# Two transformer blocks on one core: activation buffers at other phases of 128 bytes, first loads in smaller pieces, and the last down projection and norm by token

## The chip, the core and the metric

The kernel runs on one NeuronCore of a Trainium2 chip. The metric is the device time of one execution in microseconds (us). The core has five engines that run their own instruction streams: TensorE (PE in the profile, with its weight loads as PEld), VectorE (DVE), ScalarE (ACT), GpSimd (POOL) and SyncE (SP, which here issues the stream of loads). They wait for each other through semaphores. TensorE multiplies a stationary operand of 128x128, loaded before, with a moving operand of up to 512 columns, and adds into PSUM (8 banks of 512 float32 per partition). All other data stands in SBUF, 128 partitions wide.

## The reference, cut to what matters

The input x is 256 tokens of 1024 features, float32. Two blocks follow each other, each with a branch mixer, cross attention over 256 memory rows, and a feed-forward part; the first block's feed-forward part is a mixture of 16 experts. The change touches the very start, every product that reads the buffers that it moves, and the end, which is this:

```
def rmsnorm_2(x, g):
    xf = x.astype(jnp.float32)
    y = xf * lax.rsqrt(jnp.mean(xf * xf, axis=-1, keepdims=True) + EPS)
    return (y * g.astype(jnp.float32)).astype(x.dtype)

def conv_ffn(h, w_up, conv_w, conv_b, w_down):      # w_up 1024 x 5632, w_down 2816 x 1024
    u = h @ w_up
    ...                                             # three taps along the tokens, per feature
    gate, val = jnp.split(acc, 2, axis=-1)
    return (jax.nn.silu(gate) * val) @ w_down

    h = rmsnorm_2(x, pre_ffn_g[l])
    x = x + rmsnorm_2(conv_ffn(h, w_up[l], conv_w[l], conv_b[l], w_down[l]), post_ffn_g[l])
```

## The kernel before

**Layout.** Activations lie with features on the partitions and tokens along the row: `xT` is 128 x 8 x 256, tile k holding features 128k to 128k+127 of all 256 tokens. Weights come from DRAM as one stream of 326 half chunks of 128x1024 float32 (512 KB), in the order of use, into six raw buffers (`raw`, RAW = 6, line 65). SP issues these loads in order; load c waits until half chunk c-6 has been used (`load`, from line 649).

**Split products.** Most products run in three passes of a faster float type. A weight half chunk is rounded by ACT into `wh` (`round_high`), and DVE puts the rest into `wl` (line 2081); there are four slots of each (SPLIT = 4), so ACT rounds into a slot only when TensorE has finished with what it held. An activation is likewise a pair: `xh`/`xl`, `yh`/`yl`, `act_h`/`act_l`, `hid_h`/`hid_l`, and `slots` for the experts. The helper `three` issues high x high, high x low and low x high. A few half chunks (the set NATIVE) are multiplied directly from `raw` in float32.

**Placement.** One large allocation, `area`, holds a work region and behind it the x pair and the y pair (8192 bytes per partition for each of the four buffers); many other tensors are views into it. `raw`, `wh`, `wl`, `xT`, `sq` and `kT` all start at a multiple of 128 bytes. The area starts 32 bytes behind such a multiple, and so do all of `xh`, `xl`, `yh`, `yl`, `slots`, `hid_h`, `hid_l`, `act_h`, `act_l` and `back`, because their offsets in it are multiples of 128 bytes. That remainder of the address is called the phase below.

**Start.** SP loads x in two pieces of 512 KB, then raw 0 to 5. ACT's queue loads `small`, a table of gains and small weights (447 columns). DVE multiplies x by its gain (`xg32`, which shares memory with `kT`), ACT squares it, TensorE multiplies the first two chunks natively with the unnormed x, with the sum of squares put in midway (`stats(0)`), and then waits for the normed pair `xh`, `xl` (`xn_ready`, line 1000).

**Feed-forward part and end.** `steps` (line 1262) runs 11 steps over 256 hidden features each; step t computes gate and up of hidden block t+1 with `columns` and then the down product of block t (`down`, line 1270), so that the down product lags. For each of the two half chunks of the down weights `down` takes 8 blocks of 128 output features, with the weights stationary and the 256 tokens of `act` moving, 24 matmuls of 256 columns; the sums stay in PSUM banks 4 to 7 with features on the partitions. Before them it waits for `ready` (act_low written) and `low_ready` (the weights' low part). After each half chunk `half_done` rises, which frees its slot. At the end `square_bank` squares the four banks, POOL folds the squares (line 2016), TensorE sums them over the partitions (`row_stats(11)`), ACT and DVE take root and reciprocal, TensorE spreads the result over the partitions again, and DVE scales and adds the residual (`post(11, ...)`, line 2815), piece by piece; SP stores four pieces.

Of the kernel before, what the change touches and what calls it, by code (L numbers as in the profile page):

```python
# [114 lines left out]
BY_COLUMNS = (7, 9, 11)  # L115
# [40 lines left out]
SUM_TILES = {0: (0, 2, 4, 6), 4: (0, 6), 5: (0, 2, 4, 6), 11: (0, 2, 4)}  # L156
# [48 lines left out]
def build(nc, stream, xt_in, memt_in, mem2t_in, small_in, const_in, mask_in, router_in, moe_in, out_t):  # L205
    ctx = ExitStack()
    with ctx:
# [33 lines left out]
        lbt = sb("lbt", [P, 8, 8])  # L241

# [4 lines left out]
        area_at = -(-nc.sbuf_base // 32) * 32  # L247
        sb("area", [P, WORK + 4 * PAIR])
# [5 lines left out]
        xh, xl = (at(n, WORK + i * PAIR, [P, DK, T], F32R) for i, n in enumerate(("xh", "xl")))  # L254
        yh, yl = (at(n, WORK + (2 + i) * PAIR, [P, DK, T], F32R) for i, n in enumerate(("yh", "yl")))
        xpair = at("xpair", WORK, [P, 2 * PAIR], F32)
        ypair = at("ypair", WORK + 2 * PAIR, [P, 2 * PAIR], F32)
        slots = at("slots", 0, [P, 2, DK, SLOTS], F32R)
        turn_h, turn_l = (at(n, WORK + (2 + i) * PAIR, [P, TT, D], F32R) for i, n in enumerate(("turn_h", "turn_l")))
        back = at("back", WORK, [P, 5, T], F32R)  # L260
        hid_h, hid_l = (at(n, WORK + 5 * T + i * 1024, [P, 4, 2, P], F32R) for i, n in enumerate(("hid_h", "hid_l")))
# [155 lines left out]
        yF = r(DK, T)  # L417
        assert r.at <= ACT_AT

        s_small = sem("small_loaded")  # L420
        s_x = [sem(f"x_loaded{m}") for m in range(2)]
# [22 lines left out]
        y_scaled = sem("y_scaled")  # L444
# [100 lines left out]
        fsilu = sem("fsilu")  # L545
        fact_ready = sem("fact_ready")
# [38 lines left out]

        def stat_bank(k):
            return 0 if k == 11 else STAT
# [60 lines left out]
        def _(sp):  # L648
# [27 lines left out]
            for m in range(4):  # L676

                sp.wait_ge(x_new, 4 * 6 + m + 1)
                sp.dma_start(out_t[:, 2 * m:2 * m + 2, :], xT[:, 2 * m:2 * m + 2, :]).then_inc(stored, 16)
# [4 lines left out]
        def _(pe):  # L684
# [192 lines left out]
            def row_stats(k, beside=None):  # L877

                n = BY_COLUMNS.index(k)
                b = stat_bank(k)  # L880
# [85 lines left out]
            def project_native(n, x, tile_ready=None, midway=None):  # L966
# [3 lines left out]
                for j in range(2):  # L970
                    c = 2 * n + j
                    wait_raw(c)
                    for k in range(DK):
                        if tile_ready and j == 0:
                            pe.wait_ge(tile_ready, k + 1)
                        if midway and j == 0 and k == 4:
                            midway()
                        last = matmul(psum[:, u % UNITS, j * T:(j + 1) * T], raw[:, c % RAW, k * P:(k + 1) * P],
                                      x[:, k, :], k == 0, k == DK - 1)
                    last.then_inc(half_done, 1)  # L980

# [280 lines left out]
            def steps(first_chunk, count, ready, per_pass):  # L1262
# [7 lines left out]
                def down(c0, t, i, final=False):  # L1270

                    pe.wait_ge(ready, i * 2 + (t + 1))
                    for k in range(2):
                        c = c0 + k
                        pe.wait_ge(low_ready, i * per_pass + split_count(c))
                        for o in range(DK):
                            w = slice(o * P, (o + 1) * P)
                            last = three(psum[:, ACC + o // 2, (o % 2) * T:(o % 2 + 1) * T],
                                         wh[:, SLOT[c], w], wl[:, SLOT[c], w],
                                         act_h[:, t % 2, k, :], act_l[:, t % 2, k, :], False, k == 1,  # L1280
                                         skip_group_check=True)
                            if final and k == 1 and o % 2 and o < DK - 1:
                                last.then_inc(sum_done, 1)
                        last.then_inc(half_done, 1)

# [19 lines left out]
                down(2 * (first_chunk + 3 * count - 1), count - 1, 0, final=True)  # L1305
# [201 lines left out]
            steps(C_FFN, FSTEPS, fact_ready, PASS)  # L1507
            row_stats(11)
# [3 lines left out]
        def _(act):  # L1512
# [3 lines left out]
            act.dma_start(small[:], small_in).then_inc(s_small, 16)  # L1516
# [22 lines left out]
            def root_columns(k):  # L1539

                act.wait_ge(stats_done, k + 1)
                fn(cols[:, 0, :], psum[:, stat_bank(k), T:T + TT], ACT.Sqrt, scale=1.0 / D, bias=eps[:]).then_inc(cols_root, 1)
# [51 lines left out]
            for m in range(4):  # L1594
                act.wait_ge(s_x[m // 2], 16)
# [356 lines left out]
            next_input(1, 10, "pre_ffn_g", 20)  # L1952
            after(C_FFN)
# [36 lines left out]
            sums = [psum[:, ACC + m, :].rearrange("p (j t) -> p j t", j=2) for m in range(4)]  # L1990
            for m in range(4):
                if m < 3:
                    act.wait_ge(sum_done, 4 + m + 1)
                else:
                    act.wait_ge(half_done, HALVES)
                square_bank(11, m, sums[m])
            for m in range(4):
                take_scaled(yF, m, sums[m], "post_ffn_g", y_scaled)
# [1110 lines left out]
```

## Time and profile before

| what | value |
|---|---|
| median of 3 runs | 1016.92 us (1016.51 to 1019.97) |
| the profiled execution's own time | 1015.84 us |
| its span, first to last instruction | 1014.1 us |
| PE busy | 986.6 us, 97% |
| DVE busy | 744.0 us, 73% |
| ACT busy | 515.8 us, 51% |
| DMA engines, mean busy share | about half, 175 GB/s |
| granted TensorE clock, mean | 0.992 |

The span runs from the first instruction to the last. A busy figure is the time in which an engine executed something; a matmul's duration in a row includes its passage through the array, so that matmuls overlap and the distance between two starts, not the duration, is what one costs in a dense sequence. Times given as a start are microseconds from the start of the span.

### The profile page before, as it was taken

How to read it: one execution, taken by the hardware profiler on the slowest of the kernel's cores; microseconds unless marked ns; L12 is line 12 of the kernel's file. 1: busy time of each engine (PE TensorE's matmuls, PEld its weight loads, DVE VectorE, ACT ScalarE, POOL GpSimd, SP SyncE). 2: the span in 40 equal slices, each digit the busy share in tenths (PEclk: the TensorE clock that was granted, in tenths of full speed). 3: DMA queues.
4: the chain of work that ended last, by engine and by line, in shares of the span. 5: the costliest groups of instructions: out<-in, count | busy, mean ns of one | idle time of the engine just before them, and what ended most of it. 6: DMA issues, size and time to landing. Idle time of an engine off the chain costs nothing.

```text
span 1014.1 us, 17199 instructions
## 1 busy us (share of the span) xinstructions
PE 986.6 (97%) x6816; PEld 908.7 (90%) x6818; DVE 744.0 (73%) x1115; ACT 515.8 (51%) x749; POOL 55.1 (5%) x58
## 2 busy tenths in 40 slices
PE   6999999999999999999999999999999999999996
PEld 5999998989999888788788999887999889999995
DVE  5699878559757887787859688766475479787874
ACT  3445543414443766676743545453554555555553
POOL 0001001000102100000003000000110120000000
PEclk9999999999999999999999999999999999999998
DMA  7955644456530787897843544023352246556531
GB/s 283 333 164 179 215 130 145 157 175 214 174 108 1 270 276 252 286 310 279 323 161 126 166 125 167 22 83 97 133 197 95 84 166 208 189 183 187 185 124 42
DMA packets 48884, 177.89 MB, mean 175 GB/s; under 512 B 5425, under 2 KB 5681, under 8 KB 48561
## 3 DMA queue, kind: packets, MB, share of 16 engines
q1 hardware_dynamic: 47808, 173.04, 50.4%
q10 hardware_dynamic: 1008, 3.94, 1.0%
q8 instruction: 45, 0.74, 0.3%
q14 instruction: 23, 0.18, 0.1%
HBM read 175.91 MB, written 1.05 MB: 175 GB/s over the span
## 4 chain that ended last, share of the span: by engine, by line
PE 87%; DVE 10%; ACT 1%; issue 1%; DMA 1%; POOL 0%; SPq 0%; POOLq 0%; DVEq 0%; ACTq 0%
PE psum L688 86%; DVE wl L2081 3%; DVE work L2081 1%; DVE xl L2119 1%; PE psum L919 1%; DVE xT L2081 1%; DMA raw<-stream_in 1%; DVE xh L2114 0%; PE psum L1207 0%; DVE work L2886 0%; DVE rstd L2109 0%; DVE memn L2081 0%; DVE xT L2606 0%; ACT wh L1584 0%; DVE turn_l L2443 0%
## 5 line engine op out<-in xcount | busy, mean ns | idle before, releaser
L1584 ACT CAST wh<-raw 128x1024 fp32r<-128x1024 f32 x288 | 299.8, 1050 | 300.9 <-PE psum L688 257.4
L2081 DVE TENSOR_TENSOR wl<-raw,wh 128x1024 fp32r<-128x1024 f32 x288 | 345.3, 1231 | 74.5 <-ACT wh L1584 72.0
L688 PE MATMUL psum<-xh,wh 128*128 128x256 f32 x968 | 273.8, 283 | 3.4 <-DVE xl L2119 2.1
L688 PE MATMUL psum<-xl,wh 128*128 128x256 f32 x968 | 270.4, 279 | 0.0
L688 PE MATMUL psum<-xh,wl 128*128 128x256 f32 x968 | 269.8, 279 | 0.0
L688 PEld LDWEIGHTS psum<-xh,wh 128*128 128x128 f32 x968 | 181.9, 188 | 6.9 <-DVE xl L2119 2.9
L688 PEld LDWEIGHTS psum<-xl,wh 128*128 128x128 f32 x968 | 182.0, 188 | 0.2
L688 PEld LDWEIGHTS psum<-xh,wl 128*128 128x128 f32 x968 | 182.0, 188 | 0.0
L688 PE MATMUL psum<-wh,slots 128*128 128x512 f32 x320 | 103.5, 397 | 0.0
L688 PE MATMUL psum<-memn,raw 128*128 128x256 f32 x320 | 73.3, 382 | 0.0
L688 PEld LDWEIGHTS psum<-wh,slots 128*128 128x128 f32 x320 | 60.1, 188 | 14.3
L688 PE MATMUL psum<-yh,wh 128*128 128x256 f32 x256 | 71.9, 281 | 0.3 <-DVE wl L2081 0.3
L688 PE MATMUL psum<-yh,wl 128*128 128x256 f32 x256 | 71.6, 280 | 0.0
L688 PE MATMUL psum<-yl,wh 128*128 128x256 f32 x256 | 71.5, 279 | 0.0
L688 PEld LDWEIGHTS psum<-memn,raw 128*128 128x128 f32 x320 | 59.6, 190 | 9.2 <-issue 1.7
L2028 POOL TENSOR_TENSOR sq<-sq 128x512 f32<-128x512 f32 x24 | 35.3, 1471 | 554.3 <-ACT sq L1514 554.0
L688 PE MATMUL psum<-wl,slots 128*128 128x512 f32 x160 | 63.3, 395 | 0.0
L2081 DVE TENSOR_TENSOR work<-psum,rstd 128x512 f32<-128x512 f32 x38 | 26.0, 690 | 44.7 <-PE psum L688 44.5
L2200 DVE SCALAR_TENSOR_TENSOR ypair<-work,small,ypair 128x256 f32<-128x256 f32 x120 | 54.8, 524 | 0.0
L688 PE MATMUL psum<-act_h,wh 128*128 128x256 f32 x176 | 49.6, 282 | 1.8 <-DVE act_l L2081 1.0
L688 PE MATMUL psum<-act_l,wh 128*128 128x256 f32 x176 | 49.3, 280 | 0.0
L688 PEld LDWEIGHTS psum<-yh,wh 128*128 128x128 f32 x256 | 48.1, 188 | 1.2 <-issue 0.8
(265 smaller groups left out, 1628.5 us busy)
## 6 DMA issues: line engine op xcount, KB each, us to landing
raw<-stream_in SPq DMA_DIRECT2D x326, 512.0 KB, 4.6
memn<-mem_t_in ACTq DMA_DIRECT2D x2, 1024.0 KB, 9.0
xT<-x_t_in SPq DMA_DIRECT2D x2, 512.0 KB, 5.1
out_t<-xT SPq DMA_DIRECT2D x4, 256.0 KB, 2.1
const<-const_in ACTq DMA_DIRECT2D x1, 581.0 KB, 4.7
mask<-mask_in ACTq DMA_DIRECT2D x1, 512.0 KB, 14.3
vm<-moe_in ACTq DMA_DIRECT2D x1, 402.5 KB, 3.1
small<-small_in ACTq DMA_DIRECT2D x1, 223.5 KB, 4.8
```

The lines of the kernel that those rows point to most:

```text
L688: return nc.tensor.matmul(out, w, x, start=start, stop=stop, **kw)
L919: last = nc.tensor.transpose(psum[:, u % UNITS, m * T + t * P:m * T + (t + 1) * P], probs[:, (base + h) % 4, t, m * P:(m + 1) * P], ident)
L1584: nc.scalar.copy(wh[:, SLOT[c], :], raw[:, c % RAW, :]).then_inc(hi_ready, 1)
L2028: nc.gpsimd.tensor_tensor(sq[:, 0:2, :], sq[:, 0:2, :], sq[:, 2 * m:2 * m + 2, :], ALU.add).then_inc(sq_added, 1)
L2081: return v.tensor_tensor(out, a, b, op)
L2119: last = v.scalar_tensor_tensor(xl[:, k, :], xT[:, k, :], sm(name, k), f32(xh[:, k, :]), ALU.mult, ALU.subtract)
L2200: ins = v.scalar_tensor_tensor(aacc[:, c, :], x, sm("conv_w", 4 * j + c), aacc[:, c, :], ALU.mult, ALU.add)
```

## The change

It has three parts. In the area, the start is padded to a multiple of 128 bytes; the x pair is then put 32 bytes behind such a multiple (its phase is 32, as before), the y pair at phase 16 (with `turn_h`, `turn_l`, views of the same memory), and `slots`, `hid_h`, `hid_l`, `act_h`, `act_l` and the work region at phase 0. At the start the loads of x come in four pieces, two on SP's queue and two on ACT's, the first half chunk comes in two halves, and the eight gains needed first come ahead of the rest of `small`; the sum of squares moves behind the first half chunk's products. At the end the down product has `act` stationary (128 tokens) and the weights moving (512 columns), in the order high x high, low x high, high x low; the sums then stand with tokens on the partitions, so that the last norm is a sum along the row, which ACT's squaring gives by `accum_out`. The residual is transposed on TensorE, and the output leaves as rows. A DMA on ACT's queue brings the last gains, spread over the partitions (`gain`, 512 KB).

```diff
-BY_COLUMNS = (7, 9, 11)
+BY_COLUMNS = (7, 9)
...
         WORK = 12800
         ACT_AT = 8192
         PAIR = DK * T
-        area_at = -(-nc.sbuf_base // 32) * 32
-        sb("area", [P, WORK + 4 * PAIR])
+        X_AT = WORK + 8
+        HID_AT = WORK + 32 + 5 * T
+        Y_AT = WORK + 2 * PAIR + 36
+        sb("to_line", [P, 8 + -(-(-nc.sbuf_base // 32) * 32 + 32) % 128 // 4])
+        area_at = nc.sbuf_base
+        assert area_at % 128 == 0, area_at
+        sb("area", [P, Y_AT + 2 * PAIR + 28])
...
             for m in range(2):
-                q = slice(4 * m, 4 * m + 4)
+                q, w = slice(2 * m, 2 * m + 2), slice(HW // 2 * m, HW // 2 * (m + 1))
                 sp.dma_start(xT[:, q, :], xt_in[:, q, :]).then_inc(s_x[m], 16)
-            for c in range(RAW):
+                sp.dma_start(raw[:, 0, w], stream[0][:, w]).then_inc((s_first, landed[0])[m], 16)
+            for c in range(1, RAW):
                 load(c)
...
+                def product(a, t, k, tok, w, c, half):
+                    return matmul(psum[:, ACC + 2 * tok + half, :], a[:, t % 2, k, tok * P:(tok + 1) * P],
+                                  w[:, SLOT[c], half * 512:(half + 1) * 512], False, False, skip_group_check=True)
+                def down(c0, t, i):
+                    pe.wait_ge(fact_high, i * 2 + (t + 1))
+                    for k in range(2):
+                        pe.wait_ge(hi_ready, i * per_pass + split_count(c0 + k))
+                        for tok in range(TT):
+                            for half in range(2):
+                                product(act_h, t, k, tok, wh, c0 + k, half)
+                    pe.wait_ge(fact_ready, i * 2 + (t + 1))
+                    ...                                  # act_l with wh, both k
+                    for k in range(2):
+                        pe.wait_ge(low_ready, i * per_pass + split_count(c0 + k))
+                        ...                              # act_h with wl
+                        last.then_inc(half_done, 1)
...
+                def turn_residual():
+                    pe.wait_ge(x_new, 4 * 6)
+                    pe.wait_ge(unit_free, freed(U_FFN + 2 * count))
+                    ...                                  # 16 transposes of xT into banks 0 to 3
...
+                turn_residual()
+                down_last(2 * (first_chunk + 3 * count - 1), count - 1)
...
-            act.dma_start(small[:], small_in).then_inc(s_small, 16)
+            act.dma_start(small[:, 0:DK], small_in[:, 0:DK]).then_inc(s_gain, 16)
+            for m in (2, 3):
+                act.dma_start(xT[:, 2 * m:2 * m + 2, :], xt_in[:, 2 * m:2 * m + 2, :]).then_inc(s_x[m], 16)
+            act.dma_start(small[:, DK:NSMALL], small_in[:, DK:NSMALL]).then_inc(s_small, 16)
...
+            for t in range(TT):                          # DVE, the end
+                for h in range(2):
+                    half = slice(512 * h, 512 * (h + 1))
+                    dve.wait_ge(token_sq, 2 * t + h + 1)
+                    last = tt(y_rows[:, t, half], psum[:, ACC + 2 * t + h, :], gain_rows[:, half], ALU.mult)
+                    ...
+                link(last)
+                dve.wait_ge(token_root, t + 1)
+                link(v.reciprocal(token[:, 4, t:t + 1], token[:, 3, t:t + 1]))
+                dve.wait_ge(x_rows, t + 1)
+                for h in range(2):
+                    v.scalar_tensor_tensor(y_rows[:, t, half], y_rows[:, t, half], token[:, 4, t:t + 1],
+                                           psum[:, 2 * t + h, :], ALU.mult, ALU.add).then_inc(out_ready, 1)
```

How instructions move, at three places. TensorE, the down product of one step inside the loop, before (the first rows of 48 of this pattern) and then after (all 24 matmuls); `psum<-act_h,wh` names the output, then the moving and the stationary operand, and an x4 counts equal instructions in a row:

```order
4042 L688 MATMUL psum<-act_h,wh 128x256
4043 L688 MATMUL psum<-act_l,wh 128x256
4044 L688 MATMUL psum<-act_h,wl 128x256
4045 L688 MATMUL psum<-act_h,wh 128x256
4046 L688 MATMUL psum<-act_l,wh 128x256
```

```order
4151 L704 MATMUL psum<-wh,act_h 128x512 x4
4152 L1300 REGISTER_ALU
4153 L704 MATMUL psum<-wh,act_h 128x512 x4
4154 L704 MATMUL psum<-wh,act_l 128x512 x8
4155 L704 MATMUL psum<-wl,act_h 128x512 x8
```

Forty-eight matmuls of 256 columns became 24 of 512, and the operands changed sides. The loads of the start, on SP's queue, before and after:

```order
1 L666 DMA xT<-x_t_in 128x1024 x2
2 L662 DMA raw<-stream_in 128x1024 x100
```

```order
1 L680 DMA xT<-x_t_in 128x512
2 L681 DMA raw<-stream_in 128x512
3 L680 DMA xT<-x_t_in 128x512
4 L681 DMA raw<-stream_in 128x512
5 L676 DMA raw<-stream_in 128x1024 x99
```

The first weights now stand behind 256 KB of x in that queue instead of 1 MB; the other half of x moved to ACT's queue. The end of DVE's stream, before and after (`work` holds the scaled sums, `kT` the last gains after the change):

```order
676 L2820 RECIPROCAL cols<-cols 128x2
677 L2081 TENSOR_TENSOR work<-work,psum 128x512
678 L2081 TENSOR_TENSOR xT<-xT,work 128x512
679 L2081 TENSOR_TENSOR work<-work,psum 128x512
680 L2081 TENSOR_TENSOR xT<-xT,work 128x512
681 L2081 TENSOR_TENSOR work<-work,psum 128x512
682 L2081 TENSOR_TENSOR xT<-xT,work 128x512
683 L2081 TENSOR_TENSOR work<-work,psum 128x512
684 L2081 TENSOR_TENSOR xT<-xT,work 128x512
```

```order
672 L2144 TENSOR_TENSOR work<-psum,kT 128x512
673 L3008 TENSOR_SCALAR token<-token 128x1
674 L2144 TENSOR_TENSOR work<-psum,kT 128x512
675 L3012 RECIPROCAL token<-token 128x1
676 L3016 SCALAR_TENSOR_TENSOR work<-work,token,psum 128x512 x2
677 L2144 TENSOR_TENSOR work<-psum,kT 128x512
678 L3008 TENSOR_SCALAR token<-token 128x1
679 L2144 TENSOR_TENSOR work<-psum,kT 128x512
680 L3012 RECIPROCAL token<-token 128x1
681 L3016 SCALAR_TENSOR_TENSOR work<-work,token,psum 128x512 x2
```

There are eight wide operations in both, but after the change the first four belong to the first 128 tokens, whose sums are complete before the others'.

## Rows read from the trace of the kernel before

**Rows 1.** The page: busy time by engine; shares of the chain that ended last.

```profile
PE 986.6 (97%) x6816; PEld 908.7 (90%) x6818; DVE 744.0 (73%) x1115; ACT 515.8 (51%) x749; POOL 55.1 (5%) x58
...
PE 87%; DVE 10%; ACT 1%; issue 1%; DMA 1%; POOL 0%; SPq 0%; POOLq 0%; DVEq 0%; ACTq 0%
```

**Rows 2.** Stretches of PE: bounds, length, busy (matmuls), clock, DMA share, GB/s.

```profile
40.00:100.00 60.00, 60.00 (x516) 1.00 0.57 184
840.00:980.00 140.00, 140.00 (x1191) 1.00 0.58 190
522.40:532.00 9.60, 9.60 (x81) 1.00 0.18 64
372.32:383.28 10.96, 10.96 (x49) 1.00 0.85 267
319.20:320.80 1.60, 1.60 (x16) 1.00 0.00 0
```

**Rows 3.** PE's groups by form: operation, out<-moving,stationary, shapes, count, busy and mean.

```profile
L688 PE MATMUL psum<-wh,slots 128*128 128x512 f32 x320 | 103.5, 397 | 0.0
...
L688 PE MATMUL psum<-yh,wh 128*128 128x256 f32 x256 | 71.9, 281 | 0.3 <-DVE wl L2081 0.3
...
L688 PE MATMUL psum<-act_h,wh 128*128 128x256 f32 x176 | 49.6, 282 | 1.8 <-DVE act_l L2081 1.0 <-DVE wl L2081 0.7
...
L688 PE MATMUL psum<-wh,hid_h 128*128 128x512 f32 x80 | 33.0, 413 | 0.4 <-DVE wl L2081 0.4
```

**Rows 4.** Timeline of the start: start, length, engine, what [idle before, releaser].

```profile
0.75 0.87 SPq L666 DMA_DIRECT2D xT<-x_t_in  x2
...
1.67 20.52 SPq L662 DMA_DIRECT2D raw<-stream_in  x9
...
5.57 0.61 DVE L2155 TENSOR_SCALAR kT<-xT,small 128x256 f32<-128x256 f32 x2 [4.60 <-DMA small<-small_in]
...
6.71 1.15 ACT L1514 ACTIVATE sq<-xT 128x512 f32<-128x512 f32 x2 [0.17 <-DMA xT<-x_t_in]
...
8.05 3.42 PE L688 MATMUL psum<-kT,raw 128*128 128x256 f32 x8 [8.05 <-DMA raw<-stream_in]
...
13.11 1.04 ACT L1584 CAST wh<-raw 128x1024 fp32r<-128x1024 f32 x1 [5.26 <-DMA raw<-stream_in]
14.07 0.47 ACT L1514 ACTIVATE std<-psum,eps 128x256 f32<-128x256 f32 x1
...
21.25 2.35 DVE L2081 TENSOR_TENSOR wl<-raw,wh 128x1024 fp32r<-128x1024 f32 x2
...
24.93 0.47 PE L688 MATMUL psum<-xh,wh 128*128 128x256 f32 x1
```

**Rows 5.** Timeline around the first down product.

```profile
831.57 1.99 ACT L1584 CAST wh<-raw 128x1024 fp32r<-128x1024 f32 x2
...
833.33 0.43 DVE L2527 CAST act_h<-work 128x512 fp32r<-128x512 f32 x1
...
835.49 0.28 PE L688 MATMUL psum<-xh,wl 128*128 128x256 f32 x1
836.50 0.39 PE L688 MATMUL psum<-act_h,wh 128*128 128x256 f32 x1 [0.73 <-DVE wl L2081]
```

**Rows 6.** Timeline inside the loop, where slots are refilled.

```profile
907.48 1.05 ACT L1584 CAST wh<-raw 128x1024 fp32r<-128x1024 f32 x1 [0.26 <-PE psum L688]
```

**Rows 7.** The chain of waits in the second block: four transposes.

```profile
768.42 0.44 PE psum L919 x4
```

**Rows 8.** Timeline of the end.

```profile
994.79 0.28 PE L688 MATMUL psum<-act_h,wl 128*128 128x256 f32 x1
996.09 0.38 PE L688 MATMUL psum<-act_h,wh 128*128 128x256 f32 x1 [1.02 <-DVE act_l L2081]
...
1000.01 2.59 ACT L1514 ACTIVATE sq<-psum 128x512 f32<-128x512 f32 x4
...
1010.84 0.69 DVE L2081 TENSOR_TENSOR xT<-xT,work 128x512 f32<-128x512 f32 x1
```

More of the change, by code:

```diff
@@ L416, in build @@
         fconv = r(2, 4, T)
-        yF = r(DK, T)
+        y_rows = r(TT, D)
         assert r.at <= ACT_AT
+        gain_rows = kT[:].rearrange("p k t -> p (k t)")[:, 0:D]
+        sq_flat = sq[:].rearrange("p k t -> p (k t)")
         s_small = sem("small_loaded")
-        s_x = [sem(f"x_loaded{m}") for m in range(2)]
+        s_gain = sem("mix_gain_loaded")
+        s_x = [sem(f"x_loaded{m}") for m in range(4)]
+        s_first = sem("first_half_chunk_loaded")
         s_mem = sem("mem_loaded")
@@ L675, in _ @@
                 load(c)
[L676 to L679 removed]
+            for t in range(TT):
+                for h in range(2):
+                    half = slice(512 * h, 512 * (h + 1))
+                    sp.wait_ge(out_ready, 2 * t + h + 1)
+                    sp.dma_start(out_rows[:, t, half], y_rows[:, t, half]).then_inc(stored, 16)
             sp.wait_ge(stored, 64)
@@ L980, in project_native @@
                     last.then_inc(half_done, 1)
+                    if between and j == 0:
+                        between()
             def project_native_rows(n, x):
@@ L1594, in _ @@
             for m in range(4):
[L1595 removed]
+                act.wait_ge(s_x[m], 16)
                 square_part(0, m, xT)
@@ L1989, in _ @@
             loop_steps(C_FFN, FSTEPS, ffn_step)
-            sums = [psum[:, ACC + m, :].rearrange("p (j t) -> p j t", j=2) for m in range(4)]
-            for m in range(4):
-                if m < 3:
+            fn(spare[:, 0:1], eps[:], ACT.Sqrt)
+            for t in range(TT):
+                for h in range(2):
+                    m = 2 * t + h
                     act.wait_ge(sum_done, 4 + m + 1)
[L1994 to L1998, printed above, removed]
-                if m == 0:
-                    root_columns(11)
+                    fn(sq_flat[:, 512 * m:512 * (m + 1)], psum[:, ACC + m, :], ACT.Square,
+                       accum_out=token[:, h, t:t + 1]).then_inc(token_sq, 1)
+                act.wait_ge(token_sq, 2 * t + 2)
+                act.wait_ge(token_bias, t + 1)
+                fn(token[:, 3, t:t + 1], token[:, 1, t:t + 1], ACT.Sqrt, scale=1.0 / D,
+                   bias=token[:, 2, t:t + 1]).then_inc(token_root, 1)
         @block.gpsimd
@@ L2061, in _ @@
             nc.gpsimd.tensor_tensor(g4a[:], g4a[:], g4b[:], ALU.add).then_inc(gates_ready, 1)
-            for k in range(5, 12):
+            for k in range(5, 11):
                 fold(k)
@@ L3100 @@
         "moe": _moe_constants(a),
+        "gain": np.ascontiguousarray(np.broadcast_to(a["post_ffn_g_2"].reshape(1, D), (P, D))),
     }
```

128 lines of the change are left out of this document (81 added, 47 removed).

## The prediction, written before the changed kernel had run

> **What bounds the kernel now.** I read the page first: TensorE is busy for 986.6 of 1014.1 us, and the chain that ended last is PE for 87%, DVE for 10% [rows 1]. So nearly everywhere a change is worth what it does to the distance between two matmul starts, and elsewhere only at the few places where PE waits. Next I took that distance from stretches in which PE never pauses. A matmul is counted in a stretch if any of it lies inside, so those that had begun before come off. For x moving (phase 32) over weights stationary (phase 0), 256 columns: 60.00 us over 516-2 matmuls is 116.7 ns early in the kernel, and 140.00 us over 1191-2 is 117.7 ns in the last feed-forward part. For `back` over `slots`, both at phase 32: 9.60 over 81-1 is 120.0 ns. For weights moving over `slots`, 512 columns: 10.96 over 49-2 is 233 ns, twice the 256-column figure. Where the stationary operand has only 20 columns (the router): 1.60 over 16-2 is 114 ns [rows 2]. The reader is to see that the price goes by columns streamed, with some 0.456 ns a column in both widths, and that something small (114 to 120) depends on what is stationary and where it lies. Last I read the timelines where PE does wait: the start, where it stands for 8.05 us until the first weights land [rows 4]; one wait before the first down product [rows 5]; and the last 12 us, where the norm runs after the last product [rows 8].
>
> **The change, part by part.**
>
> *Start.* Before, PE's first product waits for raw 0, behind 1 MB of x and the table `small` (0.22 MB). The landings fit a line: x's second piece is used at 6.71 with 1.22 MB asked for ahead of it and itself, raw 0 at 8.05 with 1.72 MB, raw 4 at 13.11 with 3.72 MB [rows 4]. From the last two, 2.0 MB take 5.06 us, so 0.395 MB/us, and the line is 3.7 us + MB/0.395 (it gives 6.8 for x's second piece, seen at 6.71). After the change the half of raw 0 that PE needs first has 0.25 MB of x ahead of it, its own 0.25 MB, and what ACT's queue has got through by then, 0.25 to 0.5 MB: 0.75 to 1.0 MB, so it lands at 5.6 to 6.2. The first x and its gains are there before. I take 5.95 and a gain of 2.1 us. From 8.05 PE ran 16.88 us to its first split product at 24.93 [rows 4]; 5.95 + 16.88 is 22.8. What is late next: DVE's chain to the low parts. It hangs on the root at 14.07, which ACT gives after its rounding of raw 4 at 13.11, and raw 4 has the same 3.72 MB ahead of it as before, so that chain stays; its first low weights are done at 21.25 + 1.18 = 22.43 [rows 4]. That is 0.4 us ahead of 22.8, so the gain is whole, and it can't pass 24.93-22.43 = 2.5. From below: if ACT's queue took the whole of x and `small` first, raw 0's half would land at 3.7 + 1.47/0.395 = 7.4, a gain of 0.6. The extra DMA issues cost about 0.43 us each (two in 0.87), inside the first landing's wait [rows 4]. The Trainium skill ("SBUF — State Buffer", The DMA setup-cost knee) puts one transfer at 2 us plus its bytes at 436 GB/s; taken for the 1.0 MB in flight from 0.75 us that is an estimate of 5.0 us, and by it the start would gain its full 2.5. The trace doesn't agree: by that rule raw 0 with 1.72 MB would have landed at 6.7, and it did at 8.05.
>
> *First down product.* PE pauses from 835.49 + 0.12 to 836.50, 0.9 us, for the low part of the weights [rows 5]. The new order begins with high x high, which needs act_high (833.33 + 0.43) and the rounded weights (831.57 + 1.99 = 833.56), both there; low weights are needed only 16 x 0.233 = 3.7 us later. Gain 0.9; from 0.5, if the new order waits elsewhere, to 0.9.
>
> *The down product in the loop.* Ten times 48 matmuls at 117.7 ns = 5.65 us become 24 at 233.3 = 5.60 us. So -0.05 a step, -0.5 in all: halving the count buys next to nothing, since columns are the same. The slot of the first down half chunk is freed after 20 of 24 matmuls (4.67 us) instead of 24 of 48 (2.83), 1.84 us later. ACT rounds into it at 907.48 [rows 6], then at about 909.3, and the product that needs it begins four half chunks (11.3 us) after the down product began, about 915.7; rounding and subtracting take 1.05 and 1.2. So it is hidden, with some 3 us to spare. DVE's own order is unchanged, and act_high stands ready 10 us early.
>
> *The end.* Before, the last down product begins at 996.09 after a pause of 1.2 us for act_low, ends its issue at 996.09 + 48 x 0.117 = 1001.7, and the span ends at 1014.1. The last store takes 1014.1 - (1010.84 + 0.69) = 2.57 us behind the last DVE operation, and the last square is done 1000.01 + 2.59 - 1001.7 = 0.9 us behind the last matmul [rows 8]. After: PE comes free at 994.9 and turns the residual, 16 transposes at 0.11 [rows 7] = 1.75 us, to 996.65; the pause for act_low is under them, at a net price of 0.55. The sums of the first 128 tokens are complete after 12 of 24 matmuls; their first half is squared by 996.65 + 10 x 0.233 + 0.9 = 999.9. DVE then runs its stream without a gap that matters: two products with the gains and two additions at 0.70 each, 0.3 for bias, reciprocal and their handshakes, to 1003.0; and the same 3.1 for the second tokens, whose last square is done at 996.65 + 5.6 + 0.9 = 1003.15, in time. So the last DVE operation ends at about 1006.1, and with the store's 2.57 the span at 1008.7. Gain 5.4. The unknown is the squaring with a sum along the row and the additions with a scalar from SBUF: at no price more than the rows it is 5.8 (DVE at 0.61 to 0.69), at 0.1 more each and 0.1 more a handshake 4.4. The gain's DMA (512 KB on ACT's queue ahead of the feed-forward part, 1.3 us at the rate above) runs where the DMA engines are a third to half busy.
>
> *Phases.* The x pair keeps phase 32, so its products keep 117 ns. What moves: y moving, 768 matmuls of 256 columns (three times the 256 of its row), from 32 to 16; `slots` and `hid` stationary, 320+160 and 3 x 80 of 512 columns; `act`, 264 of 512 columns, counted above; all to phase 0 [rows 3]. The trace has no such pair. From below 114 ns per 256 columns, from above 120 [rows 2]; in units of 256 columns these are 768 + 2 x (480+240+264) = 2736, so from 2736 x -3.3 = -9.0 us to 2736 x +2.7 = +7.4 us. I take 0, the nearest row being phase 32 over 0, which lies between. Only `back` over `slots` is known to go from (32, 32) to (32, 0): 80 x 3 ns = -0.2. The Trainium skill ("TensorE: Matmul & The Clock Gate", Step-by-step: what each phase is for) says that moving operand and weight load have a read port each and that the load takes nothing from the running matmul. By that rule phases are worth exactly 0 and both rivals on them fall away; the sum would be the same. The trace does not bear the rule out: with a 20-column load a 256-column matmul came every 114 ns, with a full one every 117 to 120.
>
> **Sum.** -2.1 -0.9 -0.5 -0.2 -5.4 = -9.1 us on the span of 1014.1: 1005.0. Outside the span lie 1015.84-1014.1 = 1.7 us, which makes 1006.7 for the profiled execution. The median of the runs before is 1016.92, 1.1 above it; the forecast stands on the median: **1007.8 us**. Its own range, from the bounds of start and end, is 1006.0 to 1010.3.
>
> **Rivals.**
>
> *The start's gain is given back.* If raw 0's half lands at 7.4, or the products after it overtake half chunks 6 and 7, which ACT rounds only after a sigmoid that waits for DVE, the start gives 0.6: 1009.3, with the end's lower bound 1010.3. For it: ACT's queue is served beside SP's. Against: 0.4 us of slack at 22.8, and those half chunks follow PE's own pace.
>
> *The phases help.* If y at 16 and the stationary operands at 0 bring half the way to 114, that is -4.5: 1003.3. For it: 114 exists. Against: it was seen only where the load was short.
>
> *The phases hurt.* Stationary and moving operand now share one phase in 984 wide products, and equal phases gave the highest distance, 120.0 against 117 [rows 2]. At that ratio a wide one takes 240: 984 x 6.7 ns = +6.6, 1014.4, no change by measure.
>
> *Slower.* The same mechanism at a higher price: weights and act, slots or hid read from the same phase collide in each of the 984 wide products. It decides from a loss of 9.1 + 5.1 = 14.2 us on, 14 ns or 6% on each; at 20 ns more it is +19.7 and 1027.5. Against: every pair in the trace lies within 5% of another.
>
> **How the numbers follow.** Forecast 0.60, phases help 0.16, start given back 0.12, phases hurt 0.09, slower 0.03. A measurement of this kernel can tell about 0.5% from no change, 5.1 us. Faster takes the first three, 0.88; same the fourth, 0.09; slower 0.03. The range reaches from 1003.0, where most of the helping case is in, to 1011.8, short of the hurting case: it leaves out about 0.06 below and 0.11 above.
>
> **What would show each step.** The first matmul at 5.6 to 6.2 and the first split product near 22.8; no pause before the first down product; 24 matmuls of 512 columns in 5.60 us a step; 16 transposes and then the last product at about 996.6 less the 3.7 us gained before; 6.4 us from the end of the last product's issue to the end of the span, in place of 12.4. Distances of 233 for wide products and 116 to 118 for y would show the phases neutral; 228 or 240 would show the rivals. The forecast is wrong if these distances move by more than 1%, or if a pause grows in the experts' part, where DVE and PE hand over most often.

## The result and the profile after

The changed kernel's median is 1014.09 us (11 runs) against 1017.32 us for the kernel before (11 runs); the ratio, which follows the means (1013.24 and 1017.70) and not the two medians (they alone would give 0.9968), is 0.9956 with a 95% interval of 0.9938 to 0.9974. Measured a second time beside other kernels it was 0.9934 (0.9915 to 0.9952). So the change gained 4.5 us in the first measurement and 6.7 in the second, where 9.1 was forecast, and 1014.09 lies outside the range of 1003.0 to 1011.8.

The profiled execution was the quickest of its 11 (1008.61 us, span 1006.8), so it shows less loss than a usual one. Its page, busy time by engine and the shares of the chain that ended last (the same lines as [rows 1]):

```profile
span 1006.8 us, 16645 instructions
...
PE 985.6 (98%) x6544; PEld 897.2 (89%) x6546; DVE 744.3 (74%) x1118; ACT 512.7 (51%) x746; POOL 53.2 (5%) x55
...
PE 88%; DVE 7%; ACT 2%; DMA 1%; issue 1%; SPq 0%; DVEq 0%; ACTq 0%
```

DVE's share of the chain fell from 10% to 7%: that is the end. PE is busy for only 1.0 us less, although a pause and the matmuls of the last norm are gone.

The start in the changed kernel's timeline (start, length, engine, what, and in brackets the idle time before with its releaser), to be read against [rows 4]:

```profile
1.19 0.42 SPq L681 DMA_DIRECT2D raw<-stream_in  x1
...
2.60 21.97 SPq L676 DMA_DIRECT2D raw<-stream_in  x10
...
5.72 5.91 PE L704 MATMUL psum<-kT,raw 128*128 128x256 f32 x16 [5.72 <-DMA raw<-stream_in]
...
7.13 0.61 DVE L2218 TENSOR_SCALAR kT<-xT,small 128x256 f32<-128x256 f32 x2 [1.47 <-DMA xT<-x_t_in]
...
13.19 10.52 PE L704 MATMUL psum<-kT,raw 128*128 128x256 f32 x48
13.83 1.05 ACT L1646 CAST wh<-raw 128x1024 fp32r<-128x1024 f32 x1 [5.04 <-DMA raw<-stream_in]
...
21.99 2.35 DVE L2144 TENSOR_TENSOR wl<-raw,wh 128x1024 fp32r<-128x1024 f32 x2
...
23.37 0.47 PE L704 MATMUL psum<-xh,wh 128*128 128x256 f32 x1
```

The first product starts at 5.72 instead of 8.05, the first split product at 23.37 instead of 24.93: of 2.33 us won at the first, 1.56 arrive at the second.

The end, in the same view, against [rows 8]:

```profile
993.16 1.91 PE L1341 MATMUL psum<-const,xT 128*128 128x128 f32 x16
...
994.83 0.71 PE L704 MATMUL psum<-wh,act_h 128*128 128x512 f32 x2
...
997.43 0.60 ACT L1573 ACTIVATE sq<-psum 128x512 f32<-128x512 f32 x1 [5.50 <-PE psum L704]
...
997.92 0.20 ACT L1573 ACTIVATION_READ_ACCUMULATOR sq<-psum 128x1 f32 x1
...
1000.02 0.63 PE L704 MATMUL psum<-wh,act_l 128*128 128x512 f32 x2
1000.58 3.89 SPq L695 DMA_DIRECT2D out_rows<-work  x4
...
1002.70 1.41 DVE L3016 SCALAR_TENSOR_TENSOR work<-work,token,psum 128x512 f32<-128x512 f32 x2
```

The last product is issued by 1000.02 + 2 x 0.233 = 1000.5, 6.3 us ahead of the end of the span.

Stretches of PE in the changed kernel (bounds, length, busy with matmuls, clock, DMA share, GB/s): x moving, `slots` stationary, and a down product with `act` stationary.

```profile
40.00:100.00 60.00, 60.00 (x514) 1.00 0.56 190
372.38:383.29 10.91, 10.91 (x49) 1.00 0.87 274
851.93:857.27 5.34, 5.34 (x26) 1.00 0.76 253
```

By the same division as in the prediction, 60.00/512 is 117.2 ns for x (before 116.7), 10.91/47 is 232.1 for `slots` (before 233.2), and 5.34 over some 23 distances is 232 for `act`. In the last feed-forward part x went from 117.8 to 118.7. A step of the loop therefore takes 16.96 us before and after: what the down product gives, the x products take. But 117.8 is not the usual figure of the kernel before. In the three kernels traced later with x at its old address (start only, end only, and both with the old addresses) x came there every 116.7 ns and a step took 16.80 us, with the old down product as with the new one. Comparing the starts of the same matmuls in the two traces, the lead over the kernel before is 1.56 us at the first split product, 0.35 at 282 us, 0.86 at 831, 1.7 once the pause before the first down product is gone, still 1.7 at 985, and 7.3 at the end.

The question is then what the moved buffers cost. For it I took one number from each trace: the mean distance from a matmul's start to the next, over all matmuls of a kind, leaving out stretches at the lower clock and distances more than 12% above 0.456 ns a column (those hold a pause). I call these mean distances.

### The profile page after: what moved, and what is told of

It is laid out like the page before. It is cut to its first block, busy times and chain, and to the rows that moved or that the text cites. A ratio compares the mean times of both kernels' runs of the same rounds, so it can differ in the third digit from the quotient of the medians.

```text
span 1006.8 us, 16645 instructions
## 1 busy us (share of the span) xinstructions
PE 985.6 (98%) x6544; PEld 897.2 (89%) x6546; DVE 744.3 (74%) x1118; ACT 512.7 (51%) x746; POOL 53.2 (5%) x55
## 4 chain that ended last, share of the span: by engine, by line
PE 88%; DVE 7%; ACT 2%; DMA 1%; issue 1%; SPq 0%; DVEq 0%; ACTq 0%
PE psum L704 87%; DVE wl L2144 2%; DVE xl L2182 1%; DMA raw<-stream_in 1%; DVE work L2144 1%; PE psum L935 1%; ACT wh L1646 1%; DVE xh L2177 0%; PE psum L1228 0%; DVE xT L2144 0%; DVE rstd L2172 0%; DVE memn L2144 0%; DVE xT L2671 0%; DVE yl L2144 0%; DVE work L3016 0%
## 5 line engine op out<-in xcount | busy, mean ns | idle before, releaser
L704 PEld LDWEIGHTS psum<-yl,wh 128*128 128x128 f32 x256 | 48.0, 188 | 0.0
L704 PEld LDWEIGHTS psum<-yh,wl 128*128 128x128 f32 x256 | 48.0, 188 | 0.0
```

The costliest lines, as they stand in the source:

```text
L704: return nc.tensor.matmul(out, w, x, start=start, stop=stop, **kw)
```

## Experiments

**Taking the change apart.** Four kernels on one chip, timed against the kernel before, which had its median at 1017.77 us. The first is the changed kernel with its old addresses:

```diff
-        X_AT = WORK + 8
-        HID_AT = WORK + 32 + 5 * T
-        Y_AT = WORK + 2 * PAIR + 36
-        sb("to_line", ...)
+        area_at = -(-nc.sbuf_base // 32) * 32      # x at WORK, y at WORK + 2 * PAIR, hid at WORK + 5 * T
```

> The changed kernel with every buffer back at its old address (area, x and y pair, slots, hid, act, back as before); new start and new end stay. The changed kernel measured 4.4 us below the one before (ratio 0.9956) where its parts, read from its own profiled execution, sum to about 7.3. Theory A, the addresses cost time: in the changed profile the 2904 products with x moving came every 118.07 ns instead of 117.1, 2.8 us, and half of that is regained by y, slots and hid; so this kernel should be 1 to 3 us faster than the changed one: ratio to the kernel before 0.9915 to 0.994. Theory B, the addresses are neutral in the sum and start and end bring less than the one profiled execution showed: ratio 0.995 to 0.9965, as the changed kernel. Theory C, the new addresses are what brought the gain: ratio over 0.9975.

The second is the kernel before with that hunk alone applied the other way round:

> The kernel before with nothing changed but the addresses: area at a multiple of 128 bytes, x pair 32 bytes behind one, y pair 16 bytes, slots, hid, act and the work region at phase 0. Theory A (addresses cost time): x moving 118 ns and more instead of 117.1, 1 to 3 us slower, ratio 1.001 to 1.003. Theory B (neutral in the sum, as I forecast): 0.9995 to 1.0005, with x at 117. Theory C (addresses bring the gain): 0.996 to 0.998.

The third and fourth are the kernel before with only the hunks of the start, and with only those of the down product and the last norm:

> The kernel before with only the new start: four pieces of x on two queues, raw 0 in two halves, the eight gains first, sum of squares behind the first half chunk. The changed profile had its first split product at 23.37 instead of 24.93. If the start's gain is kept to the end, the ratio is 0.9985 (1.56 us). If it is given back further on (rival of the prediction), 0.9995 to 1.0. If my forecast of 2.1 us was right for most executions, 0.998.

> The kernel before with only the new down product, residual turn and norm by token, old addresses. By the changed profile: the pause before the first down product gone (0.9 to 1.0 us), the loop worth nothing, and 5.5 us at the end: 6.5 us, ratio 0.9936. Theory B (the end brings less in most executions than in the profiled one): ratio 0.996 to 0.998. Theory A says nothing against 0.9936 here, since the addresses are the old ones.

| kernel | ratio to before | 95% interval | us |
|---|---|---|---|
| start and end, old addresses | 0.9908 | 0.9892 to 0.9924 | -9.4 |
| addresses only | 1.0028 | 1.0012 to 1.0044 | +2.8 |
| start only | 0.9972 | 0.9958 to 0.9987 | -2.8 |
| down product and end only | 0.9933 | 0.9919 to 0.9947 | -6.8 |

Start and end bring 9.6 us one by one and 9.4 together; the addresses alone cost 2.8 (1.2 to 4.5). Theory A stands, B and C fall; the 0.9908 of the first kernel lies a little below theory A's 0.9915 to 0.994. The granted clock is not behind the cost of the addresses: its mean over the timed executions was 0.9909 in the addresses-only kernel and 0.9907 in the kernel before. The start gave more than the 1.56 us of the profile, but its interval (1.3 to 4.3 us) holds that number and the forecast 2.1. The same stretch in the addresses-only kernel, then in the kernel with start and end but old addresses:

```profile
40.00:100.00 60.00, 60.00 (x502) 1.00 0.55 177
```

```profile
40.00:100.00 60.00, 60.00 (x516) 1.00 0.56 188
```

With x at its new address every 60.00/500 = 120.0 ns in this stretch, at its old one 116.7. Over all x products the mean distances are 118.5 and 116.8: this stretch is one of the dearest of the addresses-only kernel.

**Which address, and what of it.** The x pair lay at byte 194720 of a partition before and at 194848 after. Both are 32 above a multiple of 128, but 160 and 32 above a multiple of 256. The high and low weights lie at 41088 and 57472, both 128 above a multiple of 256. The changed kernel ran again beside three variants. Unaltered:

> The changed kernel once more, unaltered, beside the three address variants on the same chip: ratio to the kernel before 0.994 to 0.997, and again x products every 118.0 to 118.5 ns where TensorE never pauses, against 116.8 to 117.1 in the four kernels with x at its old address. The kernel with all addresses old measured 0.9908.

Then the changed kernel with its area 128 bytes lower:

```diff
-        lbt = sb("lbt", [P, 8, 8])                 # x back at 194720: two tables moved behind the area,
-        token = sb("token", [P, 5, TT])            # the area at 143488 instead of 143616
+        sb("to_line", [P, (143488 - -(-nc.sbuf_base // 32) * 32) // 4])
```

> The changed kernel with its area 128 bytes lower (two small tables moved behind it), so that all its phases of 128 bytes stay (y 16, slots, hid, act and work 0, x 32) and only the x pair's address is again the old one, 194720 in place of 194848. Theory X, the exact address of x (not its phase of 128 bytes) sets its distance: x back at 116.8 to 117.1, weights over x at 118.3 in place of 119.9, ratio 0.988 to 0.991. Theory W, what lies around (work region, y or the stationary buffers at phase 0, touched by other engines beside the products) slows x: x stays at 118.0 to 118.5, ratio 0.994 to 0.997.

Then the kernel with start, end and old addresses, its whole area 128 bytes higher:

```diff
-        area_at = -(-nc.sbuf_base // 32) * 32      # old offsets inside the area
+        area_at = -(-nc.sbuf_base // 32) * 32 + 128
+        sb("shift", [P, 32])
```

> New start and end with all old placement, but the whole area 128 bytes higher: every phase of 128 bytes is the old one (32), and x lies at 194848 as in the changed kernel. Theory X: x at 118.0 to 118.5, weights over x 119.9, ratio 0.994 to 0.996. Theory W: x at 116.8 to 117.1, ratio 0.9908 as with the old addresses.

The next is the same with 96 in place of 128:

> New start and end, the old offsets inside the area, but the area at a multiple of 128 bytes, so that x, y, slots, hid, act and back all have phase 0, the phase of the weights. The rival of my prediction that an equal phase costs: x and y at 120.0, wide ones at 240, ratio 1.000 or more. Theory X leaves x's value open here (194816, a third address): any of 114 to 120. If phases of 128 bytes rule and are harmless: x 117, ratio 0.991.

| kernel | x residue | ratio | interval | x moving, mean distance | weights over x | weights over `slots` (its residue) |
|---|---|---|---|---|---|---|
| changed, again | 32 | 0.9934 | 0.9915 to 0.9952 | 118.5 | 119.9 | 232.8 (0) |
| x back | 160 | 0.9889 | 0.9868 to 0.9911 | 116.9 | 118.3 | 227.5 (128) |
| area + 128 | 32 | 0.9932 | 0.9914 to 0.9951 | 118.0 | 119.8 | 233.4 (32) |
| area + 96 | 0 | 0.9964 | 0.9949 to 0.9978 | 118.8 | 119.1 | 232.4 (0) |

Residues are of 256 here and from now on. Theory X stands: x, put back, has its old distance again, and a shift by 128 bytes that leaves every phase of 128 as it was spoils it. (The two ratios with x at 32, 0.9934 and 0.9932, came just below the 0.994 that was the lower end expected.) (The ratio of the kernel with x back is not x's alone: the edit lowered the whole area, so y, `slots`, `hid` and `act` changed their residues too.) The last kernel gives all operands the weights' phase of 128. It was expected at 1.000 or more by the rival on equal phases and came at 0.9964, with wide products at 232.4, not 240, so that rival has the wrong period. And there was an unexpected gain: `slots` and `act` at the weights' own residue, 128, went to 227.5. The stretch of `slots` in the changed kernel run again, and in the kernel with x back:

```profile
375.98:386.90 10.92, 10.92 (x49) 1.00 0.86 274
```

```profile
373.99:384.69 10.70, 10.70 (x49) 1.00 0.82 272
```

10.92/47 is 232.3, 10.70/47 is 227.7. In the kernel run again the stretch of x has 508 matmuls where the first execution had 514:

```profile
40.00:100.00 60.00, 60.00 (x508) 1.00 0.57 184
```

60.00/506 is 118.6. The same program, at the same addresses, had 117.2 in one execution and 118.6 in another, each mean steady over some thousand products. That is why its first profile showed only part of the loss.

**A kernel built on the rule, and points of the curve.** The changed kernel with its area at 143488 and

```diff
-        HID_AT = WORK + 32 + 5 * T
-        Y_AT = WORK + 2 * PAIR + 36
+        HID_AT = 14208                             # hid at residue 128
+        Y_AT = X_AT + 2 * PAIR                     # x and y at residue 160
```

> From the eight kernels so far I read the distances by the address modulo 256 (the weights' high and low parts both lie at 128): 256-column products with moving minus stationary of 32 came every 116.7 to 117.3 ns, of 0 every 119.9, of 160 and 144 every 118.0 to 118.7, of 128 every 118.8 to 119.0; 512-column products with the stationary operand at the weights' own 128 came every 227.5, otherwise every 232 to 233.4. This kernel is the changed one with x at 194720 and y at 211104 (both 160, difference 32), slots and act at 128 and hid moved to 128 too (also modulo 512). Theory M (modulo 256 decides, pair by pair): x and y 116.8 to 117.3, slots, hid and act all 227.5; against the kernel with x alone put back that is 768 x 1.4 + 240 x 5.0 ns = 2.3 us less, ratio 0.986 to 0.988. Theory N (the single addresses matter in some other way, for example by the buffer's size or its neighbour): hid or y do not follow and the ratio stays at 0.989.

The next three differ from it in `X_AT` alone (WORK + 16, + 24, + 0):

> As the combined kernel, but x and y 64 bytes behind the weights' residue (192 modulo 256) instead of 32. Never seen so far. Theory M leaves the value open between the seen 116.4 and 120: at 117 the ratio is that of the combined kernel, at 120 it is 3672 x 3 ns = 11 us more, 0.998.

> As the combined kernel, but x and y at 224 modulo 256, 96 bytes behind the weights. Open as well, between 116.4 and 120, a third point of the curve.

> As the combined kernel, but x and y at the weights' own residue (128 modulo 256). Theory M, from back over slots (119.9 ns in three kernels with difference 0): x and y every 119.9, 3672 x 2.9 ns = 10.6 us more than the combined kernel, ratio about 0.997. If instead a common residue is good, as it is for the 512-column products (227.5, that is 113.8 per 256 columns): 114, 11 us less, ratio 0.976.

The last three, run later, were these: `to_line` 256 bytes longer; a pad of 32 bytes ahead of the very first buffer and the area at 143520; and `X_AT = WORK + 12`.

> The combined kernel with the whole area 256 bytes higher. If the period is 256 bytes: x and y 116.9, slots and act 227 to 228, hid 229, weights over x 118.35, ratio 0.9875 as the combined kernel. If it is longer (512 or 1024): x and y between 117.5 and 120 as under the shift by 128 bytes, ratio 0.990 or more.

> The combined kernel with everything, weights and all other buffers too, 32 bytes higher: weights at 160, x and y at 192, slots, act and hid at 160 modulo 256. If the difference between the two operands decides: the same distances and 0.9875. If the absolute residues decide: other distances, between 114 and 120.

> As the combined kernel, but x and y 48 bytes behind the weights' residue (176), between the 32 (116.87) and the 64 (117.6 with x moving, 115.72 with the weights moving). By a straight line between them 117.2 with x moving and 117.0 with the weights moving, so the combined kernel's ratio, 0.9875; the differences of 16 seen so far gave 116.4 to 118.2.

| kernel | ratio | interval | x | y | weights over x | `slots` | `hid` | `act` |
|---|---|---|---|---|---|---|---|---|
| combined (difference 32) | 0.9875 | 0.9855 to 0.9895 | 116.9 | 116.9 | 118.4 | 227.1 | 229.0 | 227.7 |
| difference 64 | 0.9879 | 0.9855 to 0.9903 | 117.6 | 117.5 | 115.7 | 227.0 | 229.1 | 228.2 |
| difference 96 | 0.9949 | 0.9932 to 0.9967 | 119.9 | 120.0 | 118.2 | 227.3 | 229.0 | 228.2 |
| difference 0 | 0.9958 | 0.9939 to 0.9977 | 119.9 | 119.9 | 119.9 | 227.0 | 228.9 | 227.7 |
| combined, area + 256 | 0.9864 | 0.9839 to 0.9890 | 116.8 | 117.0 | 118.4 | 226.9 | 229.0 | 227.8 |
| combined, all + 32 | 0.9860 | 0.9841 to 0.9879 | 117.0 | 117.3 | 118.4 | 227.2 | 228.9 | 227.7 |
| difference 48 | 0.9894 | 0.9875 to 0.9914 | 118.4 | 118.3 | 120.5 | 227.0 | 228.7 | 228.2 |

Theory M stands in the main: 256 bytes more change nothing, 32 bytes more on both operands change nothing, and difference 0 gives the 119.9 that `back` over `slots` gave. Two things go against the difference alone. `back` over `slots` lies at difference 32 in the changed kernel too, with both operands 128 bytes higher than where the kernel with x back has them; its 80 products came every 117.9 ns in all three executions with those addresses (changed, again, addresses only), and every 116.7 in the four with the lower ones or with both 32 or 256 bytes above these (x back, combined, all + 32, area + 256). And in the kernel with difference 48 the weights moving over x and over y have the same difference and came every 120.5 and 117.8. So the addresses decide, and mostly by their difference, but the full rule isn't shown. The kernel with difference 0 was expected at 0.997 and came at 0.9958: its mean granted clock was 0.9951 against the combined kernel's 0.9932, which at an estimated 1 us for each 0.001 is some 1.9 us of the 10.6 expected between the two. `hid` followed only to 229.0, not 227.5, and the kernel with x back lies 1.4 us above the combined one by the ratios, not 2.3, with intervals that overlap. The straight line through 32 and 64 failed: 48 gives 118.4 and, with the weights moving over x, 120.5; the curve isn't smooth. The stretch of x in the combined kernel with its stretch of `slots` and a down product of the loop, and the first two of these with difference 0:

```profile
40.00:100.00 60.00, 60.00 (x516) 1.00 0.59 192
373.80:384.46 10.66, 10.66 (x49) 1.00 0.86 278
866.19:871.43 5.24, 5.24 (x26) 1.00 0.54 185
```

```profile
40.00:100.00 60.00, 60.00 (x502) 1.00 0.57 186
379.71:390.37 10.66, 10.66 (x49) 1.00 0.83 271
```

60.00/514 is 116.7 against 60.00/500 = 120.0, while `slots` has 10.66/47 = 226.8 in both: one common residue is the worst place for the 256-column products and the best for the 512-column ones. A step of the loop takes 16.67 us in the combined kernel, 0.29 less than in the two profiles compared here and 0.13 less than the 16.80 of the kernels with old addresses. It beats both: 12.7 us below the kernel before (10.7 to 14.8), at a median of 1005.13.

## Why the prediction was wrong

**Phases: the step that failed.** The prediction said "The x pair keeps phase 32, so its products keep 117 ns", and took 0 for the rest. The phase of 128 is not what a product follows, and x did move: by 128 bytes, from a difference of 32 to one of 160 against the weights. Its mean distances in the four profiles that have it there are 118.0 (this kernel, first execution), 118.5 (again), 118.5 (addresses only) and 118.0 (area + 128) against 116.8 to 117.1 in the six at the old address. 2904 products at 0.9 to 1.7 ns more are 2.6 to 4.9 us; `slots`, `hid` and `act`, now at residues 0, 128 and 0, give back 480 x 0.6 + 240 x 3 + 264 x 1.2 ns = 1.3 us. Another 288 products with the weights moving over x cost 1.6 ns more each, 0.5 us. The 768 y products came every 116.4 ns in the first execution and 118.2 in the second, against 117.3 before: from 0.7 us less to 0.7 more. The addresses alone measured +2.8, and the changed kernel in its two measurements lies 2.6 and 4.9 above the one with old addresses (0.9934 and 0.9956 against 0.9908). Part of these two, and most of what they differ by, goes with the granted clock, whose mean over the timed executions was 0.9940 and 0.9925 against 0.9948: at an estimated 1 us for each 0.001 (2 us at half clock lower the mean over 1000 us by 0.001, and cost 1 us where PE has work) that is 0.8 and 2.3 us, and 1.8 and 2.6 remain for the addresses. The forecast's -0.2 and its bounds of -9.0 to +7.4 held the value, but those bounds left x out, the largest group of all with 2904 products. In the trace of before x, y, `slots`, `hid` and `act` all lay at residue 160, so no row there could tell the period; what it could have told is that the addresses had to be compared as they are, not by the remainder that the change is described by.

**Load against moving operand.** The distance depends on where the operand loaded lies against the operand moving. The trace of before had shown 114 ns with a 20-column load; the runs add mean distances of 115.7 to 120.5 for the very same full load and the same 256 columns. The rule of the Trainium skill drawn on in the prediction ("TensorE: Matmul & The Clock Gate", Step-by-step: what each phase is for), that the load takes nothing from the running matmul, would make these equal; the measurement decides against it.

**Phases help, phases hurt.** Neither rival had the place right. Equal phases of 128 were to make wide products 240 ns; they made them 232.4. Equal residues of 256 made them 227 to 230 (230 for `hid` in the changed kernel). What did hurt was the 256-column x product, in neither rival. The size of the hurt, +2.8, lies between the forecast and the hurting rival's +6.6.

**Start: 2.1 forecast, 1.56 in the profile, 2.8 (1.3 to 4.3) timed.** The first product at 5.72 is inside the 5.6 to 6.2 forecast. Two terms behind it missed. First, "that chain stays" was wrong: raw 4's rounding starts at 13.83, not 13.11. SP issues the whole half chunks from 2.60 on instead of from 1.67 [rows 4], which is the likely cause, though no run tests it alone; the first low weights are done at 21.99 + 1.18 = 23.17, and the split product at 23.37 comes right behind them. Counting megabytes ahead was not enough; the issue times seem to count too. Second, PE's 16.88 us from first to split product became 17.65: the first 16 products took 5.75 us, 0.36 each, where later ones take 10.52/48 = 0.22. Two neighbouring stretches of the changed kernel's PE:

```profile
5.72:10.00 4.28, 4.28 (x10) 1.00 1.05 414
10.00:11.47 1.47, 1.47 (x9) 1.00 1.03 412
```

Up to 10.1 us the products came every 0.427 us (once 0.56 in between, behind the x piece that DVE had waited for at 7.13), from then on every 0.216. In the kernel before the pace changed at 11.0. So PE began 2.33 us earlier, but the quicker pace began only 0.9 earlier. The two paces stand almost as the two levels of the clock, 1.2 and 2.4 GHz, but the clock column reads 1.00 in both stretches, so it isn't shown that the clock was behind it. Over the thirteen other profiles with the new start the split product came between 23.17 and 24.43, over three with the old one between 24.93 and 25.64.

**First down product.** The pause is gone; the product starts at 834.82, 1.68 ahead of [rows 5] where x before it was 0.86 ahead: 0.8 of the 0.9 forecast.

**Loop.** 24 matmuls at 232.1 are 5.57 us, forecast 5.60; no new wait appeared at the slots. The 0.05 a step forecast came from a profile with its distances at 117.7. With the old addresses a step took 16.80 us with the old down product (start only) and with the new one (end only), so the 0.5 us forecast for the loop does not show.

**End: 5.4 forecast.** 6.3 us from the last issue to the end of the span, forecast 6.4. Between 985 us and the end the lead grows by 7.3 - 1.7 = 5.6. The squaring with a sum along the row costs 0.60 and a read of 0.20, which lies beside DVE's work. The last product was due at about 996.6 less 3.7, 992.9, and came at 994.83, since only 1.7 us had been gained before it. Down product and end alone measured 6.8 (5.4 to 8.2); that 0.9 + 0.5 + 5.4 is also 6.8 is in part luck, as the 0.5 does not show.

**The sum.** Without its addresses the change is worth 9.4 us (7.7 to 11.0); start, down products and end were forecast at 8.9. The term that was mis-sized is the placement's, -0.2 forecast and +2.8 (1.2 to 4.5) measured; together they give 6.6, and the second measurement had 6.7. The first had 4.5, at the lower granted clock told above. The forecast's own range has a slip too: by its own bounds (2.5 or 0.6 for the start, 0.9 or 0.5, and 5.8 or 4.4 for the end) it runs from 1007.0 to 1010.7, not from 1006.0 to 1010.3; this changes nothing in the verdict.

## What to carry to other kernels

When a buffer moves, compare its full address, here modulo 256 bytes, with that of the operand it is multiplied with, and measure the distance between matmul starts for each pair before and after; a description by a smaller remainder hides moves. For these float types the 256-column products with x moving went best with x 32 bytes behind the stationary operand, the 512-column ones with both at one residue; between the best and the worst place lay 2 to 3% of a product. The curve is uneven, so new points must be measured. A single profile can catch a lucky execution: time the parts separately when a change of half a per cent is made of several.

## What the runs showed that I had not expected

A mean distance holds over long stretches and then jumps. Within one execution some thousand products in a row come at a mean of 116.7, 117.8, 118.7 or 120.0 ns; single distances run through a short pattern that repeats (116, 117, 117 in one, 115 to 120 in another, 120 throughout in a third). At a difference of 160 which of these means it is changes between executions of one program. The y pair of the changed kernel, at difference 16, shows it most: a stretch of the same 192 products in its first execution, then in the one run again.

```profile
706.00:726.00 20.00, 20.00 (x179) 1.00 0.65 229
```

```profile
712.00:732.00 20.00, 20.00 (x169) 1.00 0.61 218
```

20.00/177 is 113.0 and 20.00/167 is 119.8; from start to start it was 113.4 and 120.0, one below every 256-column distance of [rows 2], the other as dear as the worst place. Over all y products this difference gave 116.4, 117.2 and 118.2 in three executions.

Mean distances of the 256-column products by the difference (moving less stationary, modulo 256), over whole executions:

| difference | x or y moving | weights moving over x or y |
|---|---|---|
| 0 | 119.9 | 119.9 |
| 16 | 116.4 to 118.2 | |
| 32 | 116.7 to 117.3 | |
| 48 | 118.3 to 118.4 | |
| 64 | 117.5 to 117.6 | |
| 96 | 119.9 to 120.0 | 119.8 to 120.0 |
| 112 | | 119.7 |
| 128 | 118.8 to 119.0 | 118.6 to 119.1 |
| 144 | 118.7 | |
| 160 | 118.0 to 118.5 | 118.2 to 118.7 |
| 192 | | 115.7 |
| 208 | | 120.5 over x, 117.8 over y |
| 224 | | 118.3 to 118.4 |
| 240 | | 118.3 |

Where both were seen, they agree. Why the two streams meet at all, and by what mechanism, stays open.

The lower clock (0.50, 1.2 in place of 2.4 GHz) comes in short stretches ahead of the end. In all profiles together they stand at four places of the program, near 350, 587, 734 and 807 us, and which of the four an execution has changes. The first two rows are of the kernel before, with a clock column of 0.50; the third is of the addresses-only kernel, in a stretch that the kernel before passed at full clock:

```profile
731.30:734.50 3.20, 3.20 (x10) 0.50 0.02 5
806.40:809.60 3.20, 3.17 (x8) 0.50 0.03 8
```

```profile
353.60:360.20 6.60, 6.60 (x20) 0.50 0.48 158
```

PE is at work throughout (in the second row for 3.17 of 3.20 us), so such a stretch costs an estimated half of its length. What PE did just before was little: ahead of 731.3 the one-column sums of a norm, with waits of 0.35 and 0.55 us, and ahead of 353.6 small products of the experts' part with a wait of 0.66. The kernel before had 6.8 us at the lower clock ahead of its end and the addresses-only kernel 13.7, which alone is an estimated 3.4 us between the two profiles, more than the 2.8 us measured for the addresses; hence the mean distances without them.
